# A residual product by token group, and its normalise on ScalarE, in a two-layer hybrid diffusion step

**Profiler page.** One profiled execution on the slowest core, in us unless ns is written; L12 is line 12 of the kernel. 1 busy time (PEld: TensorE's weight loads), 2 busy tenths in 40 slices (PEclk: granted clock), 3 DMA queues, 4 the chain that ended last, 5 costly groups with the idle time before them and its releaser, 6 DMA issues.

```text
span 1268.3 us, 15753 instructions
## 1 busy us (share of the span) xinstructions
PE 1134.2 (89%) x5573; PEld 913.8 (72%) x5573; DVE 851.5 (67%) x1217; ACT 701.7 (55%) x1005; POOL 172.0 (14%) x148
## 2 busy tenths in 40 slices
PE   5699999879899999699999979649999999999980
PEld 1588885458689889588887468538888788788870
DVE  2574686635575445674667854539889889889965
ACT  1444455434444444444455644428888888888861
POOL 6040002003251000340002003240000000000001
PEclk7699999989899999799999989769999999999995
DMA  9776657994259855556665964059999999999952
GB/s 332 270 270 229 197 171 267 387 340 142 92 163 402 289 174 184 169 162 204 231 199 167 382 248 146 21 217 323 382 378 384 369 388 383 373 388 380 377 210 99
DMA packets 165848, 332.56 MB, mean 262 GB/s; under 512 B 6528, under 2 KB 27120, under 8 KB 165792
## 3 DMA queue, kind: packets, MB, share of 16 engines
q1 hardware_dynamic: 158288, 307.78, 69.3%
q0 software_dynamic: 7472, 24.03, 5.4%
q10 hardware_dynamic: 32, 0.01, 0.0%
HBM read 314.48 MB, written 17.30 MB: 262 GB/s over the span
## 4 chain that ended last, share of the span: by engine, by line
PE 81%; DVE 7%; DMA 4%; ACT 4%; issue 3%; POOL 0%; SPq 0%; ACTq 0%; DVEq 0%; POOLq 0%
PE bank L1207 24%; PE bank L1209 24%; PE bank L1208 23%; DMA raw<-in_ada_w 3%; PE bank L1377 2%; ACT w_hi L533 2%; PE bank L1274 1%; PE bank L1463 1%; PE bank L1332 1%; DVE w_lo L769 1%; PE bank L1321 1%; DVE st L774 1%; PE bank L1484 1%; DVE mx L1117 1%; PE bank L1493 1%
## 5 line engine op out<-in xcount | busy, mean ns | idle before, releaser
L769 DVE TENSOR_TENSOR w_lo<-raw,w_hi 128x1024 fp32r<-128x1024 f32 (+1 forms) x476 | 557.6, 1203 | 248.3 <-ACT w_hi L533 246.2
L533 ACT ACTIVATE w_hi<-raw 128x1024 fp32r<-128x1024 f32 (+1 forms) x504 | 501.2, 1009 | 380.6 <-PE bank L1209 380.5
L1207 PE MATMUL bank<-w_hi,xT_hi 128*128 128x512 f32 (+1 forms) x1056 | 408.8, 387 | 16.1 <-DVE w_lo L769 12.4
L1209 PE MATMUL bank<-w_lo,xT_hi 128*128 128x512 f32 (+1 forms) x1056 | 403.9, 382 | 0.0
L1208 PE MATMUL bank<-w_hi,xT_lo 128*128 128x512 f32 (+1 forms) x1056 | 403.7, 382 | 0.0
L1207 PEld LDWEIGHTS bank<-w_hi,xT_hi 128*128 128x128 f32 x1056 | 200.4, 190 | 57.3 <-issue 10.4
L1209 PEld LDWEIGHTS bank<-w_lo,xT_hi 128*128 128x128 f32 x1056 | 200.1, 189 | 35.0
L1208 PEld LDWEIGHTS bank<-w_hi,xT_lo 128*128 128x128 f32 x1056 | 200.7, 190 | 33.7
L1207 PE MATMUL bank<-w_hi,hT_hi 128*128 128x512 f32 x360 | 141.6, 393 | 0.0
L1209 PE MATMUL bank<-w_lo,hT_hi 128*128 128x512 f32 x360 | 140.7, 391 | 0.0
L1208 PE MATMUL bank<-w_hi,hT_lo 128*128 128x512 f32 x360 | 140.6, 390 | 0.0
(11 more groups left out here) (230 smaller groups left out, 883.2 us busy)
## 6 DMA issues: line engine op xcount, KB each, us to landing
raw<-in_w_in SPq DMA_DIRECT2D x52, 1024.0 KB, 5.1
raw<-in_ada_w SPq DMA_DIRECT2D x48, 1024.0 KB, 11.3
raw<-in_moe_w_gate SPq DMA_DIRECT2D x32, 1024.0 KB, 7.5
raw<-in_moe_w_up SPq DMA_DIRECT2D x32, 1024.0 KB, 8.2
raw<-in_moe_w_down SPq DMA_DIRECT2D x32, 1024.0 KB, 7.7
raw<-in_moe_w_gate SPq DMA_DIRECT2D x16, 768.0 KB, 8.8
raw<-in_moe_w_up SPq DMA_DIRECT2D x16, 768.0 KB, 7.4
raw<-in_moe_w_down SPq DMA_DIRECT2D x16, 768.0 KB, 7.8
```

The source lines that it names most:

```text
L533: nc.scalar.activation(w_hi[:, unit, 0:n], raw[:, r, at:at + n], ACT.Copy).then_inc(hi_done, 1)
L769: V.tensor_tensor(w_lo[:, unit, 0:n], raw[:, ring(q, s)[0], at:at + n], w_hi[:, unit, 0:n].bitcast(F32), ALU.subtract).then_inc(lo_done, 1)
L1207: pe.matmul(o, hi, wh, start=start, stop=False)
L1209: return pe.matmul(o, hi, wl, start=False, stop=stop)
```

**Starting point.**

| what | value |
|---|---|
| time, median of 3 (lowest to highest) | 1266.36 us (1265.62 to 1267.76) |
| the profiled execution: its own time, its span | 1270.39 us, 1268.3 us |
| TensorE matmul busy, share of the span | 1134.2 us, 89% |
| TensorE weight load busy | 913.8 us, 72% |
| VectorE busy | 851.5 us, 67% |
| ScalarE busy | 701.7 us, 55% |
| GpSimd busy | 172.0 us, 14% |
| chain that ended last: TensorE, VectorE, DMA, ScalarE | 81%, 7%, 4%, 4% |
| TensorE waiting for the normalised x (transposes, line 1264) | 21.8 us in 6 waits, longest 7.3 us |

**Reference program.**

```python
for l in range(DEPTH):
    ...
    m_p, k_p, v_p = token_mixers(modulate(xp, mp[0], mp[1]), *mix_w, None, None, None, None)
    ...
    xp = layer_norm(ALPHA * xp + mp[2] * m_p, ln1_g[l], ln1_b[l])
    ...
    hp = modulate(xp, mp[3], mp[4])
    ...
    f_p = swiglu(hp, ffn_w_gate[i], ffn_w_up[i], ffn_w_down[i])   # layer 0; layer 1: top 2 of 8 experts
    ...
    xp = layer_norm(ALPHA * xp + mp[5] * f_p, ln2_g[l], ln2_b[l])
```

**Patch.** The last slot of the residual product is run for token group 0 over all four units, and then for group 1 (`rows_by_group`). The gate broadcast after the mixer's product is issued ahead of that slot. VectorE gates, adds and takes the statistics of group 0 while TensorE still works on group 1. The normalise moves from VectorE to ScalarE, as one activation with scale `rstd` and bias `-mean * rstd`; VectorE makes the bias. The transposes of group 1 stand inside the next product's first block, behind two units of group 0 (except ahead of the router). ScalarE's square-root table is loaded ahead of the norm that follows the dense SwiGLU.

```diff
-            def ln_std(n):
-                for g in range(G):
-                    act.wait_ge(stats_ok, G * n + g + 1)
-                    nc.scalar.activation(sd[:, g:g + 1], mv[:, g, 1:2], ACT.Sqrt, bias=eps_c[:, 0:1]).then_inc(std_ok, 1)
-
-            def modulate(n):
-
-                for g in range(G):
-                    act.wait_ge(xhat_t, G * n + g + 1)
-                    for k in range(4):
-                        ins = nc.scalar.activation(modulated[:, g, k, :], bank[4 * g][:, k * T:(k + 1) * T], ACT.Identity,
-                                                   bias=modB[:, n, k, g:g + 1], scale=modA[:, n, k, g:g + 1])
-                    ins.then_inc(mod_act, 1)
-                    act.wait_ge(mod_act, G * n + g + 1)
-                    act.wait_ge(mod_dve, G * n + g + 1)
-                    nc.scalar.activation(xT_hi[:, :, g, :], modulated[:, g, :, :], ACT.Copy).then_inc(mod_hi, 1)
+            def ln_std(n, g):
+                act.wait_ge(stats_ok, G * n + g + 1)
+                nc.scalar.activation(sd[:, g:g + 1], mv[:, g, 1:2], ACT.Sqrt, bias=eps_c[:, 0:1]).then_inc(std_ok, 1)
+
+            def ln_scale(n, g):
+
+                act.wait_ge(nmr_ok, G * n + g + 1)
+                if n % 2 == 1:
+                    act.wait_ge(kv_kept, 64 * (n // 2 + 1))
+                nc.scalar.activation(xhat[:, g, :], x[:, g, :], ACT.Identity, bias=nmr[:, g:g + 1], scale=rstd[:, g:g + 1])\
+                    .then_inc(xhat_ok, 1)
...
+            def to_next(n, q):
+
+                hi(q, 0, (0, 1))
+                ln_std(n, 0)
+                ln_scale(n, 0)
+                hi(q, 0, (2,))
+                act.wait_ge(coef_ok, n + 1)
+                modulate(n, 0)
+                hi(q, 0, (3,))
+                ln_std(n, 1)
+                ln_scale(n, 1)
+                modulate(n, 1)
...
-                hi(q0, 0, kind=FULL)
-                gate_broadcast(2 * l + 1)
-                ln_std(2 * l + 1)
-                act.wait_ge(coef_ok, 2 * l + 2)
-                modulate(2 * l + 1)
...
+                to_next(2 * l + 1, q0)
                 if l == 0:
                     for e in range(DENSE_PARTS):
-                        expert(q0 + e * Q_EXPERT, e)
+                        expert(q0 + e * Q_EXPERT, e, e + 1 == DENSE_PARTS)
+                    nc.scalar.activation(sd[:, G:G + 1], eps_c[:, 0:1], ACT.Sqrt)
+                    to_next(2, turn0[1])
...
-            def normalise(n, g):
+            def scales(n, g):
                 dve.wait_ge(std_ok, G * n + g + 1)
                 then(V.reciprocal(rstd[:, g:g + 1], sd[:, g:g + 1]))
-                V.tensor_scalar(xhat[:, g, :], x[:, g, :], mv[:, g, 0:1], rstd[:, g:g + 1], ALU.subtract, ALU.mult)\
-                    .then_inc(xhat_ok, 1)
+                V.scalar_tensor_tensor(out=nmr[:, g:g + 1], in0=mv[:, g, 0:1], scalar=-1.0, in1=rstd[:, g:g + 1],
+                                       op0=ALU.mult, op1=ALU.mult).then_inc(nmr_ok, 1)
...
-            def residual_norm(n, first_half, second_half):
+            def residual_norm(n, q):
 
 
                 dve.wait_ge(bc_ok, 4 * (n + 1))
...
                     bc = gate_bc[n % 2][g][:, half * COL:(half + 1) * COL]
                     return V.tensor_tensor(bc, bank[4 + 2 * g + half][:, :], bc, ALU.mult)
 
-                first_half()
-                for g in range(G):
-                    gated(g, 0)
-                second_half()
                 def add(g):
                     then(V.scalar_tensor_tensor(out=x[:, g, :], in0=x[:, g, :], scalar=ALPHA, in1=gate_bc[n % 2][g],
                                                 op0=ALU.mult, op1=ALU.add))
 
+                dve.wait_ge(group_out, 2 * n + 1)
+                gated(0, 0)
+                dve.wait_ge(group_out, 2 * n + 2)
                 then(gated(0, 1))
                 dve.wait_ge(x_ok, n + 1)
                 add(0)
                 statistics(0)
+                multiplied(dve, q, 2, 1)
+                gated(1, 0)
+                scales(n + 1, 0)
+                multiplied(dve, q, 2)
                 then(gated(1, 1))
-                if n % 2 == 0:
-                    dve.wait_ge(kv_kept, 64 * (n // 2 + 1))
-                normalise(n + 1, 0)
                 add(1)
+                modulate(n + 1, 0)
+                modulated_rests(n + 1, 0)
                 statistics(1)
-                if n < 2 * DEPTH - 1:
-                    modulate(n + 1, 0)
-                normalise(n + 1, 1)
-                if n < 2 * DEPTH - 1:
-                    modulated_rests(n + 1, 0)
-                    modulate(n + 1, 1)
-                    modulated_rests(n + 1, 1)
+                scales(n + 1, 1)
+                modulate(n + 1, 1)
+                modulated_rests(n + 1, 1)
...
+                        if norm and g == 0 and unit == 2:
+                            transpose_xhat(norm, 1)
...
+            def rows_by_group(q, s, lhs_hi, lhs_lo, k0, k1):
+
+                first = cut((1, k1 - k0), 0)[1]
                 for g in range(G):
-                    pe.wait_ge(xhat_ok, G * n + g + 1)
-                    for k in range(KD):
-                        ins = pe.transpose(bank[4 * g + k // 4][:, (k % 4) * T:(k % 4 + 1) * T],
-                                           xhat[:, g, k * P:(k + 1) * P], ident[:, :])
-                    ins.then_inc(xhat_t, 1)
+                    for unit in range(PARTS):
+                        if g == 0:
+                            unit_ready(q, s, unit)
+                        c0, c1 = (k0, k0 + first) if unit % 2 == 0 else (k0 + first, k1)
+                        for k in range(c0, c1):
+                            ins = mm3(ACC[g][unit // 2][:, :], lhs_hi[:, k, g, :], lhs_lo[:, k, g, :],
+                                      part(w_hi, unit, k - c0, COL), part(w_lo, unit, k - c0, COL), False, k == k1 - 1)
+                        if g == G - 1:
+                            ins.then_inc(parts_free, 1)
+                        elif unit % 2 == 1:
+                            ins.then_inc(group_out, 1)
...
+                    if last and d == CHUNKS - 1:
+                        rows_by_group(q + j // SLOTS, j % SLOTS, hT_hi, hT_lo, k0, k1)
+                        continue
...
-                row_block(q0 + 1, 2, ACC, xT_hi, xT_lo, 4, 8, False, True)
+                gate_broadcast(2 * l + 1)
+                rows_by_group(q0 + 1, 2, xT_hi, xT_lo, 4, 8)
                 q0 += 2
-                gate_broadcast(2 * l + 1)
                 pe.wait_ge(bc_ok, 4 * (2 * l + 2))
-                transpose_xhat(2 * l + 1)
+                transpose_xhat(2 * l + 1, 0)
+                if l:
+                    transpose_xhat(2 * l + 1, 1)
```

More of the change, by code:

```diff
@@ L89, in program @@
         mv = sb("mv", [P, G, 2])
-        sd = sb("sd", [P, G])
+        sd = sb("sd", [P, G + 1])
         rstd = sb("rstd", [P, G])
+        nmr = sb("nmr", [P, G])
         mx = sb("mx", [P, 2, 2])
@@ L186, in program @@
         vec_t, vec_ok = sem("vec_t"), sem("vec_ok")
-        stats_ok, std_ok, xhat_ok, x_ok = (sem(n) for n in ("stats_ok", "std_ok", "xhat_ok", "x_ok"))
+        stats_ok, std_ok, nmr_ok, xhat_ok, x_ok = (sem(n) for n in ("stats_ok", "std_ok", "nmr_ok", "xhat_ok", "x_ok"))
+        group_out = sem("group_out")
         ada_cols, ada_kept, coef_ok = sem("ada_cols"), sem("ada_kept"), sem("coef_ok")
@@ new lines, in ln_scale, with modulate @@
+            def ln_scale(n, g):
[4 more added lines that the diff above has]
+                    .then_inc(xhat_ok, 1)
+            def modulate(n, g):
+                act.wait_ge(xhat_t, G * n + g + 1)
+                for k in range(4):
+                    ins = nc.scalar.activation(modulated[:, g, k, :], bank[4 * g][:, k * T:(k + 1) * T], ACT.Identity,
+                                               bias=modB[:, n, k, g:g + 1], scale=modA[:, n, k, g:g + 1])
+                ins.then_inc(mod_act, 1)
+                act.wait_ge(mod_act, G * n + g + 1)
+                act.wait_ge(mod_dve, G * n + g + 1)
+                nc.scalar.activation(xT_hi[:, :, g, :], modulated[:, g, :, :], ACT.Copy).then_inc(mod_hi, 1)
@@ L563, in gate_broadcast, with expert @@
                         .then_inc(bc_ok, 1)
-            def expert(q, ec):
+            def expert(q, ec, last):
                 for j in range(PER_EXPERT):
                     nq, ns, n = q + (j + 1) // SLOTS, (j + 1) % SLOTS, (KINDS + [FULL])[j + 1]
-                    hi(nq, ns, (0, 1), n)
+                    ahead = j < PER_EXPERT - 1 or not last
+                    if ahead:
+                        hi(nq, ns, (0, 1), n)
                     if j in (2, 4, 6):
@@ L578, in expert @@
                         ins.then_inc(hT_hi_ok, 1)
-                    hi(nq, ns, (2, 3), n)
+                    if ahead:
+                        hi(nq, ns, (2, 3), n)
                     if j in (0, 2, 4):
@@ L632, in _ @@
             act.wait_ge(const_ok, 1)
-            ln_std(0)
+            for g in range(G):
```

(51 more changed lines are left out.)

**Predicted.** TensorE was taken to bound the kernel, waiting for the chain at three places. Terms 0 - 5 + 2.5 = -2.5 us, less some contention, gave 1264.3 us, between 1259.5 and 1269.5.

**Outcome.** Run time stayed within half a per cent, up by 0.3%.

The changed kernel takes 1271.01 us (median of 7, 1269.51 to 1273.77) against 1267.76 us before (median of 7): a ratio of 1.003, with a 95% interval of 1.0019 to 1.004. The medians differ by 3.25 us (by themselves a ratio of 1.0026, inside the interval), so the change made the kernel slower. The kernel before had taken 1266.36 us when the prediction was made, 1.4 us less than here. The profiled execution took 1272.39 us, with a span of 1270.3 us.

A forecast was written before the change was run, and what follows sets the result against it.

The forecast's parts named there:

- walked the chain: At the three places: TensorE's waits recomputed place by place with measured durations; sum -2.5 us, less some contention.
- The exposed broadcast: Ahead of the mixer's last slot: the gate broadcast, hidden before in TensorE's gap, delays everything by 3.7 us.
- The order by group at the first mixer: Behind the first mixer: the first block starts about 3 us earlier, but its end moves by about 0.
- Its two halves: First mixer's block: about 3 us earlier start; then 1 to 2 us of transposes and about 1 us waiting for group 1's split.
- Ahead of the router: Router needs both groups: broadcast and group 1's longer chain make it start about 2.5 us later than 814.68.
- Behind the dense SwiGLU: No broadcast to expose there: the block starts about 7 us earlier and ends about 5 us earlier.
- The table load: Behind the dense SwiGLU: said to shrink together with TensorE's 7.31 us wait; no size of its own.
- The normalise on ScalarE moves nothing at the ends: At the kernel's start and end: the normalise moves nothing.
- Contention as the way to the slow side: VectorE's chain beside GpSimd's: 2 us at each place, with exposed broadcasts, would give about 1270 us; slower had 0.19.

**Why the prediction was wrong.**

The kernel became 3.25 us slower (ratio 1.003, interval 1.0019 to 1.004) where 2.1 us faster was forecast as the likeliest case, and its time of 1271.01 us lies above the range that was given, 1259.5 to 1269.5 us. (1.4 us of the distance is not the change: the kernel before took 1267.76 us beside the changed one, and 1266.36 us when the forecast was made.) The main cause of the outcome is that the gate broadcast, which the change issues ahead of the mixer's last slot, is exposed: 32 small matmuls of 3.73 us in all at each of two places, which before ran while TensorE had to wait for VectorE anyway. Two runs show it. With that move alone made in the kernel before, the kernel took 5.9 us more (3.6 to 7.4 us), 3.26 and 3.24 us of it at the two places. With the rest of the change kept, and the broadcast put into the wait behind group 0's transposes, the kernel took 1261.93 us against 1268.0 us before (ratio 0.994), about 9 us less than with the change as made. So the rest of the change is a gain here, and the place of the broadcast turned it into a loss.

The prediction had this cost, and at the right size. The step that failed is another: it walked the chain with the durations that VectorE's instructions have when GpSimd does not run beside them, and took only about 0.4 us off its sum for contention. Measured, the hold-up cost 3.4 us at the three places: with GpSimd's subtracts behind each residual cut from 1024 columns to 64 (the subtraction of the other columns is left out), the kernel took 1267.81 us against 1268.23 us before, about 3 us under the change as made.

Term by term follows below. Each place is timed in one profiled execution of each kernel, from the first matmul of the broadcast or of the residual product's last slot, whichever is first, to group 1's first matmul in the next product's first block, or to the router's first matmul.

- **The exposed broadcast: right.** The prediction priced it at 3.7 us at each mixer, and took it into its sum.
- **The order by group at the first mixer, "moves by about 0": too good by 1.3 us.** The place took 31.67 us instead of 30.40. VectorE's add of group 1 took 2.29 us instead of 1.23, and its new bias instruction 0.85 instead of 0.16 us, because GpSimd's 2.4 us subtracts ran beside them. With those subtracts cut to 64 columns the two took 1.23 and 0.16 us, and the place 30.38 us. Its two halves then also came out as walked: the block started 2.9 us earlier (3 forecast) and took 2.9 us longer up to group 1 (2 to 3 forecast).
- **Ahead of the router, "2.5 us later": too good by 1.1 us, from the same step.** The place grew by 3.6 us (27.47 to 31.05); with the short subtracts it grew by 2.5. That group 1's longer chain ends this stretch was right: with group 1's statistics and normalise moved ahead of group 0's split, the place shrank by 1.75 us.
- **Behind the dense SwiGLU, "about 5 us": it gained 3.1 us.** 1.0 us of what is missing is the same hold-up: in the kernel before it lay on group 0's add (3.27 us, then 1.21 for group 1's), and the change moved it onto group 1's (1.23, then 2.75 us). With the short subtracts the place gained 4.1. The last 0.9 us lie in the block itself: with the short subtracts it started 7.4 us earlier (7 forecast), but took 3.3 us longer up to group 1 where 2 were forecast. 1.0 of these 3.3 us are a term that the walk did not have, more time at the lower clock: the block's first twelve matmuls took 5.26 us at a granted clock of 0.50, against 4.25 us at 0.64 in the kernel before. The table load, which the prediction counted among what shrinks there, was not on the chain before: it had ended 3.24 us before ScalarE got the statistics.
- **No term for any other stretch: 1.4 us missing.** Between the first block behind the dense SwiGLU and the second mixer's last slot the changed kernel took 244.74 us instead of 243.35. TensorE's granted clock was lower in one stretch behind the attention of layer 1 (the last section). Whether the change brings that about is open.
- **The normalise on ScalarE moves nothing at the ends, and had no price of its own at the places.** With it back on VectorE at the three places the kernel took 1271.67 us, and each place stayed within 0.25 us, so that it had no price there was right. The ends were not tried by themselves.
- **Contention as the way to the slow side, at about 1270 us: right as a mechanism.** It cost 1.0 to 1.3 us at each place instead of the 2 us named. A row of the kernel before already showed an add of 3.27 us beside one of 1.21 us. With 3.4 us for it, and nothing for the clock, the forecast would have been slower by about 1 us instead of faster by about 2.

The terms added up to -2.5 us (the forecast took 2.1 of it). They missed 3.4 us of hold-up on VectorE, 1.4 us in the stretch between, and 0.9 us behind the dense SwiGLU: together 5.7 us, which leads from -2.5 to +3.2. That this meets the measured 3.25 us so closely is in part luck: the profiled executions of the two kernels are only 2.0 us apart, because the rest of the kernel was 1.1 us shorter in the changed one's.

**What to carry to other kernels.**

Work that an engine does while it would wait anyway has no price until it is moved: before moving it ahead of the engine's bound work, look for a wait that it still fits into, as the 4.8 us behind group 0's transposes here. Splitting a residual by token group pays only as far as the second group's chain is not queued behind the first one's on in-order engines. Where the next stage needs both groups it paid next to nothing here: with the broadcast in the wait, the stretch up to the router took 27.30 us, against 27.47 us before, while the first mixer's took 26.54 us against 30.40. When a chain is walked with durations from a trace, use the longer one of two for each VectorE instruction that reads two tensors in SBUF and will run beside GpSimd.

**What the runs showed of the hardware.**

**VectorE waits for whole GpSimd instructions.** In the changed kernel the bias instruction (128x1 elements, both inputs in SBUF, 0.16 us with the subtracts cut to 64 columns) took 0.85 us and ended where GpSimd's subtract of 2.41 us ended (325.43 and 325.41); its next one took 0.25 us and again ended with a subtract (334.89 and 334.87). The add of 1.23 us ended 1.1 us behind the end of the next subtract; the third subtract then took 3.31 instead of 2.4 us. The statistics, with one input in SBUF, took 1.28 us with a subtract beside them all along (332.56 to 333.84, the subtract from 332.41 to 334.87) and 1.29 us in the kernel before with GpSimd idle; the gating, with one input in PSUM and one in SBUF, took 0.69 us beside a subtract and 0.69 us in the run with short ones. The Trainium skill, page "SBUF — State Buffer", section "Who interferes with whom", says that a VectorE instruction with two SBUF inputs contends with a GpSimd instruction that reads SBUF, and that one with at most one SBUF input, outside the faster two-port modes, does not. Its section "Summary: rules for kernel authors" says that the second one to issue is blocked until the first is done. The trace agrees, with the numbers above, and so does the run with short subtracts (0.16 and 1.23 us). The normalise on VectorE, which has one SBUF tensor as input, was held up too: 1.39 us beside GpSimd against 0.81 us with GpSimd idle. The section "Who interferes with whom" lists this instruction among those that can take the shared ports in a faster mode; this agrees with the 1.39 us, but no run here shows the mode.

**The granted clock differed in a stretch with the same work.** Behind the attention of layer 1 TensorE's clock falls to the lower of its two levels, 1.2 GHz, and comes back to 2.4. The stretches of the kernel before (granted clock is the third number from the end):

```profile
736.00:746.00 10.00, 5.41 (x31) 4.92 (x31) 5.14 (x11) 3.23 (x9) 1.12 (x2) 0.59 1.05 391
746.00:756.00 10.00, 10.00 (x45) 8.39 (x44) 5.33 (x6) 4.45 (x6) 0.00 (x0) 0.89 0.07 29
```

and those of the changed kernel, taken 2.44 us earlier, which is by how much it was ahead there:

```profile
733.56:743.56 10.00, 5.63 (x26) 5.05 (x26) 4.78 (x11) 2.81 (x9) 1.12 (x2) 0.50 1.05 386
743.56:753.56 10.00, 10.00 (x45) 8.51 (x44) 4.68 (x6) 4.77 (x6) 0.00 (x0) 0.82 0.09 34
```

TensorE is busy for 5.4 to 5.6 of 10 us before the clock is back, in both. The changed kernel has 0.50 and 0.82 where the kernel before has 0.59 and 0.89, so it was granted 1.6 us less of full clock there (0.09 and 0.07 of 10 us each). A matmul of the layer's last products comes 1.20 us ahead of the kernel before, where one ahead of this stretch came 2.44 us ahead. From the first block behind the dense SwiGLU to the second mixer's last slot the seven profiled executions fall into two sorts: 243.4 us (the kernel before, the same with the broadcast alone moved ahead of the slot, and the changed kernel with the broadcast in the wait) and 244.6 to 244.7 us (the changed kernel, and it with the normalise back on VectorE, with group 1's statistics earlier ahead of the router, and with short subtracts). What decides between them was not tried, and with one execution of each kernel it is not shown that a kernel always falls into the same sort; what is shown is only that the same work there took 1.2 to 1.4 us longer in one sort than in the other.
